# Router logits from the transposed residual in a decoder layer with 32 experts, the last tile in two halves

### What does this kernel compute?

```
h   = x + concat(attention(x), spatial_gating(x)) @ w_out     # 1024 tokens x 1024, float32
hn  = h * rsqrt(mean(h*h) + 1e-6) * norm_ffn_g                # second norm
g_logits = hn @ wg + bg      # 4 groups
e_logits = hn @ we + be      # 32 experts, 8 in a group
# best group, then the two best experts in it; gates by softmax
# every chosen expert: silu(hn @ w_gate) * (hn @ w_up) @ w_down, weighted, added to h
```

### What does the change do?

The transposed rows are now those of the residual sum `h`, before the norm. The gain `norm_ffn_g` is multiplied into the router's weights once, at the start, and the inverse root `rs2` is applied to the logits as they are taken from PSUM. The router weights are laid out by `(k p)` instead of `(p k)`, since `h` is not dealt as `hn2` is. In the last pass TensorE takes the logits of tile 6 at half, and transposes and multiplies the last tile in two halves of 512 columns. VectorE begins the choice for seven tiles during the last pass, with the last residual add between its parts, and makes the last tile's `hn2` after the choice. The store of that tile stands behind ScalarE's first weight split. Three scratch tiles change places.

```diff
-                 (router[:, :, 0:NG], router_group_w[0].rearrange("(p k) n -> p k n", p=P)),
-                 (router[:, :, NG:], router_expert_w[0].rearrange("(p k) n -> p k n", p=P)),
+                 (router[:, :, 0:NG], router_group_w[0].rearrange("(k p) n -> p k n", p=P)),
+                 (router[:, :, NG:], router_expert_w[0].rearrange("(k p) n -> p k n", p=P)),
+                 (gcol[:, :], norm_ffn_g.rearrange("l (k p) -> p (l k)", p=P)),
...
@@ ScalarE
+            def turned_copy(t):
+
                 act.wait_ge(h_turned, t + 1)
                 if t:
                     act.wait_ge(logits, t)
-                copy(hnT2[:, :, :], PS[1][:, :].rearrange("p (k n) -> p k n", n=P)).then_inc(hT_done, 1)
+                copy(hT2[:, :, :], PS[1][:, :].rearrange("p (k n) -> p k n", n=P)).then_inc(hT_done, 1)
+
+            def last_half(b):
+
+                act.wait_ge(h_turned, T + b)
+                act.wait_ge(logits, T - 1)
+                copy(hT2[:, 4 * b:4 * b + 4, :], bank(2 + b).rearrange("p (k n) -> p k n", n=P)).then_inc(hT_done, 1)
...
-                if step >= 6:
+                if step == 6:
                     second_norm(step)
-                norm_out(step)
+                if step < T - 1:
+                    turned_copy(step)
+                    norm_out(step)
+            last_half(0)
+            last_half(1)
+            second_norm(T - 1)
 
             def split_gate_up(i):
 
                 for c in range(GU):
                     if isinstance(i, int) and i == 0 and c == 1:
+                        norm_out(T - 1)
...
@@ VectorE
             def take_logits(t):
+                dve.wait_ge(rs2_ready, t + 1)
                 dve.wait_ge(logits, t + 1)
-                dve.tensor_tensor(lg[:, ORDER[t], :], bank(6 + t % 2)[:, 0:NG + NE], rbias[:, :], ALU.add).then_inc(lg_done, 1)
+                dve.scalar_tensor_tensor(out=lg[:, ORDER[t], :], in0=bank(6 + t % 2)[:, 0:NG + NE],
+                                         scalar=rs2[:, t:t + 1], in1=rbias[:, :], op0=ALU.mult, op1=ALU.add)\
+                    .then_inc(lg_done, 1)
...
             dve.wait_ge(small_in, 16 * len(SMALL))
+            dve.tensor_tensor(router[:, :, :], router[:, :, :],
+                              gcol[:, :].unsqueeze(2).broadcast_to([P, KD, NG + NE]), ALU.mult).then_inc(router_scaled, 1)
...
-                residual(t, b)
+                if step < T - 1:
+                    residual(t, b)
                 if step:
                     take_logits(step - 1)
-            second_norm(T - 1)
...
                                        pen[:, ts, :].unsqueeze(3).broadcast_to([P, size, NG, EG]), ALU.add))
+                between()
                 for m, r, oh in (("m1", "r1", oh1), ("m2", "r2", oh2)):
...
             dve.wait_ge(lg_done, T - 1)
-            top_two(slice(1, T), 1)
+            top_two(slice(1, T), 1, lambda: residual(T - 1, 1))
             take_logits(T - 1)
             dve.wait_ge(lg_done, T)
-            top_two(slice(0, 1), 2)
+            top_two(slice(0, 1), 2, lambda: None)
             dve.tensor_tensor(R8["dm"], R8["m2"], R8["m1"], ALU.subtract).then_inc(dm_ready, 1)
+            second_norm(T - 1)
...
@@ TensorE
-            for step in range(T):
+            for step in range(T - 1):
                 t, b = EARLY_OUT + step // 2, step % 2
                 if b == 0 and t + 1 < T:
                     turn_mixed(t + 1)
                 project_out(t, b)
                 if step:
                     router_logits(step - 1)
-                turn_normed(step)
-            router_logits(T - 1)
+                turn_summed(step)
+            project_out(T - 1, 1, range(0, 4))
+            router_logits(T - 2)
+            turn_last(0)
+            project_out(T - 1, 1, range(4, KD))
+            router_logits(T - 1, range(0, 4))
+            turn_last(1)
+            router_logits(T - 1, range(4, KD))
```

More of the change, by code:

```diff
@@ L128, in build @@
         rbias = const("rbias", [P, NG + NE], F32)
+        gcol = const("gcol", [P, KD], F32)
         posi = const("posi", [P, T], I32)
@@ L159, in build @@
         sq2 = place("sq2", [P, D], F32, at_gmix)
-        hnT2 = place("hnT2", [P, KD, P], F32, at_ln)
+        hT2 = place("hT2", [P, KD, P], F32, at_ln)
         lg = place("lg", [P, T, NG + NE], F32, at_sq)
@@ L248, in build @@
         W0 = C + 16 * KB
-        ev = place("ev", [P, T, NE], F32, W0 + 4 * KB)
-        rk = place("rk", [P, T, NE], F32, W0 + 5 * KB)
+        ev = place("ev", [P, T, NE], F32, A + 36 * KB)
+        rk = place("rk", [P, T, NE], F32, A + 37 * KB)
         hot_column = place("hot_column", [P, 2 * T, NT], BF16, W0 + 6 * KB)
@@ L254, in build @@
         hot_row = place("hot_row", [P, 2 * T, P], BF16, W0 + 10 * KB)
-        rk12 = place("rk12", [P, 2, T, NE], F32, A + 36 * KB)
-        cnt = place("cnt", [P, T, NE], BF16, W0 + 14 * KB)
+        rk12 = place("rk12", [P, 2, T, NE], F32, W0 + 4 * KB)
+        cnt = place("cnt", [P, T, NE], BF16, at_sq + 2 * KB)
         cmpt = place("cmpt", [P, OVER + 1, NE], F32, A + 58 * KB)
@@ L310, in build @@
                              "table_ready", "slots_ready"))
-        eid_ready, rtab, zeroed = sem("eid_ready"), sem("rtab"), sem("zeroed")
+        eid_ready, rtab, zeroed, router_scaled = sem("eid_ready"), sem("rtab"), sem("zeroed"), sem("router_scaled")
         ew_in = [sem(f"ew_in{c}") for c in range(CHUNKS)]
@@ L634, in _ @@
                 rstd(rs2[:, t:t + 1], ss2[:, t:t + 1], D).then_inc(rs2_ready, 1)
-            pool.wait_ge(h_turned, T)
+            pool.wait_ge(h_turned, T + 1)
             pool.memset(xg[0][:, :], 0.0).then_inc(zeroed, 1)
@@ L1191, in second_norm @@
                     dve.wait_ge(hn2_out[t % 2], 16 * (t // 2))
-                    dve.wait_ge(h_turned, t - 1)
                 dve.scalar_tensor_tensor(out=dealt_out(hn2[:, t % 2, :]), in0=in_order(h[:, ORDER[t], :]),
@@ L1219, in _, with top_two @@
             oh1, oh2 = oh12[:, 0], oh12[:, 1]
-            def top_two(ts, n):
+            def top_two(ts, n, between):
                 size = ts.stop - ts.start
@@ L1585, in early_out, with project_out @@
                 project_part(t, b, range(4 * part, 4 * part + 4), bank(4))
[L1587 to L1591, removed]
+            def project_out(t, b, kks=range(KD)):
+                if kks.start == 0:
+                    pe.wait_ge(mix_lo_done, t - EARLY_OUT + 1)
+                    pe.wait_ge(h_ready, 2 * t if t == EARLY_OUT else 2 * t - 1 + b)
+                project_part(t, b, kks, bank(4 + b))
             for u in range(2):
@@ L1616, in _, with turn_summed, turn_last, router_logits @@
                     values(H * T - 1)
-            def turn_normed(t):
-                pe.wait_ge(hn2_ready, t + 1)
+            def turn_summed(t):
+                pe.wait_ge(h_ready, 2 * t + 2)
                 if t:
                     pe.wait_ge(hT_done, t)
-                turn(PS[1][:, :], hn2[:, t % 2, :]).then_inc(h_turned, 1)
-            def router_logits(t):
-                pe.wait_ge(hT_done, t + 1)
+                turn(PS[1][:, :], h[:, ORDER[t], :]).then_inc(h_turned, 1)
+            def turn_last(b):
+                pe.wait_ge(h_ready, 2 * T - 1 + b)
+                pe.wait_ge(hT_done, T - 1)
+                turn(bank(2 + b), h[:, ORDER[T - 1], BANK * b:], 4).then_inc(h_turned, 1)
+            def router_logits(t, kks=range(KD)):
+                pe.wait_ge(hT_done, T + kks.start // 4 if t == T - 1 else t + 1)
                 if t == 0:
                     pe.wait_ge(o_done, H * T)
+                    pe.wait_ge(router_scaled, 1)
                 if t >= 2:
                     pe.wait_ge(lg_done, t - 1)
-                for b in range(KD):
-                    ins = pe.matmul(bank(6 + t % 2)[:, 0:NG + NE], hnT2[:, b, :], router[:, b, :],
+                for b in kks:
+                    ins = pe.matmul(bank(6 + t % 2)[:, 0:NG + NE], hT2[:, b, :], router[:, b, :],
                                     start=(b == 0), stop=(b == KD - 1))
-                ins.then_inc(logits, 1)
-            for step in range(T):
+                if kks.stop == KD:
+                    ins.then_inc(logits, 1)
+            for step in range(T - 1):
                 t, b = EARLY_OUT + step // 2, step % 2
```

### Where does the old version spend its time?

The page is one execution under the profiler, slowest core; times in us unless marked ns, Lnnn a source line. Parts: engine busy times, 40 slices in busy tenths (PEclk is TensorE's granted clock), DMA queues, the critical chain, the costliest instruction groups (busy, mean ns, idle before and its releaser), DMA issues.

```text
span 1220.9 us, 15188 instructions
## 1 busy us (share of the span) xinstructions
PE 1095.4 (90%) x5344; PEld 897.4 (73%) x5345; DVE 825.3 (68%) x797; ACT 666.8 (55%) x803; POOL 361.1 (30%) x450
## 2 busy tenths in 40 slices
PE   5999999969997899962899999999999999999930
PEld 4888888846885678862688888888888888888820
DVE  5422136665676443359489899888898898988826
ACT  5222122133675443232378778777787877878720
POOL 4038039930275433102021312222122112222110
PEclk9999999995998999985899999999999999999975
DMA  8211110030010010151699999999999999999729
GB/s 282 85 45 51 52 43 9 1 138 17 19 35 19 19 36 35 70 225 38 256 356 381 386 387 381 391 409 385 400 403 373 390 382 386 370 367 364 281 95 395
DMA packets 66572, 267.37 MB, mean 219 GB/s; under 512 B 15073, under 2 KB 15713, under 8 KB 49633
## 3 DMA queue, kind: packets, MB, share of 16 engines
q1 hardware_dynamic: 55584, 245.82, 52.6%
q0 software_dynamic: 9792, 16.80, 3.7%
q10 hardware_dynamic: 1152, 4.19, 0.8%
HBM read 259.96 MB, written 25.69 MB: 234 GB/s over the span
## 4 chain that ended last, share of the span: by engine, by line
PE 82%; DVE 7%; POOL 4%; ACT 2%; DMA 2%; issue 2%; POOLq 0%; SPq 0%; ACTq 0%; DVEq 0%
PE ps L1543 12%; PE ps L1545 12%; PE ps L1544 12%; PE ps L1696 10%; PE ps L1417 7%; PE ps L1701 5%; PE ps L1427 5%; PE ps L1429 5%; PE ps L1428 5%; PE ps L1508 4%; PE ps L1538 2%; POOL rp L575 1%; POOL inv L537 1%; DVE h L1408 1%; PE ps L1632 1%
## 5 line engine op out<-in xcount | busy, mean ns | idle before, releaser
L720 ACT ACTIVATE ew_hi<-ew_raw 128x2048 fp32r<-128x2048 f32 x198 | 374.2, 1914 | 74.6 <-DMA ew_raw<-in_expert_w_up 45.3
L1336 DVE TENSOR_TENSOR ew_lo<-ew_raw,ew_hi 128x2048 fp32r<-128x2048 f32 x132 | 296.2, 2288 | 31.0 <-ACT ew_hi L720 30.3
L1543 PE MATMUL ps<-ew_hi,xT_hi 128*128 128x512 f32 x528 | 210.6, 399 | 7.1 <-DVE ew_lo L1336 4.8
L1545 PE MATMUL ps<-ew_hi,xT_lo 128*128 128x512 f32 x528 | 207.2, 393 | 0.0
L1544 PE MATMUL ps<-ew_lo,xT_hi 128*128 128x512 f32 x528 | 206.8, 392 | 0.0
L1343 DVE TENSOR_TENSOR ew_lo<-ew_raw,ew_hi 128x2048 fp32r<-128x2048 f32 x66 | 150.0, 2291 | 23.6 <-ACT ew_hi L720 23.5
L659 POOL COPY idx<-slots 128x1 int32 (+1 forms) x33 | 42.0, 1273 | 291.7 <-ACT y L720 291.7
L1427 PE MATMUL ps<-w_hi,hn_lo 128*128 128x512 f32 x320 | 125.6, 393 | 0.8 <-DVE w_lo L1021 0.8
L1428 PE MATMUL ps<-w_lo,hn_hi 128*128 128x512 f32 x320 | 124.9, 390 | 0.0
L1429 PE MATMUL ps<-w_hi,hn_hi 128*128 128x512 f32 x320 | 124.8, 390 | 0.0
L1543 PEld LDWEIGHTS ps<-ew_hi,xT_hi 128*128 128x128 f32 x528 | 100.1, 190 | 27.6 <-issue 5.0
(11 more groups left out here) (255 smaller groups left out, 1867.4 us busy)
## 6 DMA issues: line engine op xcount, KB each, us to landing
ew_raw<-in_expert_w_gate SPq DMA_DIRECT2D x66, 1024.0 KB, 7.8
ew_raw<-in_expert_w_up SPq DMA_DIRECT2D x66, 1024.0 KB, 8.6
ew_raw<-in_expert_w_down SPq DMA_DIRECT2D x66, 1024.0 KB, 7.2
w_raw<-in_w_in SPq DMA_DIRECT2D x40, 256.0 KB, 2.7
yin<-expert_rows SPq DMA_DIRECT2D x8, 1024.0 KB, 12.2
xin<-in_x SPq DMA_DIRECT2D x8, 512.0 KB, 8.4
wo_raw<-in_w_out SPq DMA_DIRECT2D x1, 4096.0 KB, 12.9
h<-in_x SPq DMA_DIRECT2D x8, 512.0 KB, 3.4
```

The costliest lines, as they stand in the source:

```text
L720: return nc.scalar.activation(dst, src, ACT.Copy)
L1336: dve.tensor_tensor(ew_lo[:, c, :], ew_raw[:, c, :], ew_hi[:, c, :].bitcast(F32), ALU.subtract)\
L1543: pe.matmul(dst, hi, w_hi, start=first, stop=False)
L1545: return pe.matmul(dst, lo, w_hi, start=False, stop=last)
```

### What were the times without the change?

| what | value |
|---|---|
| median of 3 runs | 1223.02 us (1222.55, 1223.02, 1228.86) |
| profiled execution, its own time | 1222.74 us |
| span of the profiled execution | 1220.9 us |
| busy share TensorE / VectorE / ScalarE / GpSimd | 90% / 68% / 55% / 30% |
| 510 to 532 us: TensorE busy, granted clock | 22.00 of 22.00 us, 1.00 |
| 532 to 564 us: TensorE busy, granted clock; VectorE busy | 9.75 of 32.00 us, 0.59; 26.25 us |
| 564 to 576 us: TensorE busy, granted clock | 2.13 of 12.00 us, 0.50 |
| first 100 us: TensorE waits for a split projection weight (`w_lo`) | once, 0.8 us |
| GpSimd's mask, which waits for all small loads; TensorE's transpose of its result | starts at 35.03 us; 39.51 us |
| last store of `hn2`: issued; ScalarE's wait for it ends | 536.93 us; 545.69 us |

### Faster or slower?

Change in run time: -0.41%.

| | before | with the change |
|---|---|---|
| median of 20 runs | 1223.51 us (1221.31 to 1230.90) | 1220.28 us (1217.72 to 1226.11) |
| ratio of the times | | 0.9959, 95% interval 0.9946 to 0.9972 |
| profiled execution, own time and span | 1222.74 and 1220.9 us | 1221.19 and 1219.5 us |
| mean granted clock of that execution | 0.947 | 0.943 |

What follows compares the result with a forecast made beforehand. TensorE's output projection, then VectorE's chain through the choice of experts, were taken to set the time around the change. 2.65 us gained, about 0.45 us added for scaling: net 2.2 us, 1220.8 us predicted, range 1217.8 to 1223.5.

Steps and rivals of the forecast that it cites:

- the last residual add: VectorE, behind the last pass: waits a little for TensorE's end of pass at 534.25 us, ends at 535.15.
- the last logits would long be there: Last tile, by 540.1 us: after the residual only a copy, a square and a power, about 3 us.
- mostly hidden under the counting matmuls: Last norm, 1.96 us, ahead of the counts' copy in VectorE's order: copy begins at 546.5, not 545.85 us.
- The term that was too small: VectorE up to the copy of the counts: begins at 546.5 instead of 549.19 us, 2.65 us gained.
- The step that failed: Expert stage behind VectorE's chain: it waits for that chain, so what the chain gains, the end gains.
- a weak way to lose 1 us: Last normalised rows stored 10 us later, ScalarE's expert splits wait for that store; could give back 1 us.
- The scaling of the router weights: VectorE in the start, ahead of the weight split TensorE awaits: 288 columns, about 0.45 us added.
- The way to the other side: Start: gain's 4-byte load delays small loads some 8 us, about 4 us spare; 4 us stall, 1225 us.

Runs made afterwards that it cites:

- the algebra alone: Full change with the last pass whole, last tile transposed in one piece and its norm ahead of the choice; 1223.29 us, ratio 0.9986 to the kernel before.

### Why was the prediction right, and where it was mis-sized?

**The main cause.** The gain comes from the order of VectorE's work behind the last pass. Once the logits are made from the sum `h`, the last tile's square, power and norm need no longer stand ahead of the choice of experts. From the start of the last pass to the copy of the counts it was 22.58 us before and is 19.52 us now. With the algebra alone, norm still ahead of the choice, it was 22.64 us, so the new way to the logits is worth nothing by itself. With the norm put behind the choice it was 20.50 us (2.14 us gained). The halves and the choice begun during the pass bring the remaining 0.98 us.

**What the prediction said of that stretch was right.** It had the last residual add end 8.55 us after the start of the last pass; it ended after 8.49. It said that the last logits would long be there, and VectorE never waited for them. It said that the norm would be mostly hidden under the counting matmuls; the copy of the counts, which had 1.37 us of idle time ahead of it, now follows the norm with none.

**The term that was too small.** From the start of the last pass to the copy of the counts 2.65 us were to be gained, and 3.06 were. The norm was counted with its full duration of 1.96 us, where the next operation starts 1.82 us after the norm's start (534.94 to 536.76 before, 546.55 to 548.37 after); the rest is 0.14 us by which the choice goes on sooner after the residual add, and rounding.

**The step that failed: all behind the counts was taken as unmoved.** The forecast let the whole gain at the counts reach the first expert matmul unchanged. From the copy of the counts to the first expert matmul it was 26.62 us before and is 26.19 us now. Two things moved there, against each other. The store of the last normalised rows is now issued 19.7 us after the start of the last pass instead of 10.3 and lands 7.24 us after its issue, and ScalarE's splits and its exponential stand behind it, so VectorE's gates lost 0.53 us. The prediction named the late store as a weak way to lose 1 us. It reckoned with the longer last pass for the residual add alone, and not for the loads of the first expert's weights: they wait for the end of that pass, start 7.72 us after its beginning instead of 5.51, and the store lands among them. With the norm and the store behind the choice but the last pass whole, the loads started after 5.50 us, the store landed 2.6 us sooner after the start of the pass, and VectorE did not wait for the exponential at all. How much of the 0.53 us is due to the store and how much to the later loads was not separated.

Nor did the prediction see what that small delay does: VectorE's long weight splits (2.29 us each) then begin just after GpSimd has begun to issue the first gather instead of 0.5 us before, and the issue takes 1.32 us instead of 2.98. When the store was given room of its own, so that nothing waited for it, the issue took 2.98 us again and the first expert matmul came 0.41 us later, not earlier. When four useless operations of 0.2 us were then put ahead of the splits in that kernel, the issue took 1.32 us and the matmul came 0.20 us earlier.

The Trainium skill, SBUF — State Buffer, section "SBUF: two separate sides", says that VectorE and GpSimd share a pair of ports as an exclusive lock: of a VectorE operation with two inputs in SBUF and a GpSimd operation that reads SBUF, the one that starts first has it for its whole instruction, and the other waits. The splits have two inputs in SBUF, and the gather reads its row numbers there. In one direction this case's traces agree: with the store free the first split ended at 563.87 us (561.58 + 2.29), and the issue that began at 562.07 ended at 565.05, 1.19 us after it. In the other direction they do not: the first split of the full change began 0.23 us into the issue and took its usual 2.29 us, and the issue went on beside it to its end at 565.56 us. Which part of the issue needs the ports is not shown.

**The start.** The scaling of the router weights was to cost 0.45 us. It takes 0.45 us on VectorE, and the way from the copy of the turned mask weights to the next weight split grew from 7.59 to 7.94 us, 0.35 us. TensorE's waits for these splits came to 0.8 us before and to 0.6 to 1.4 us in the five kernels with the scaling, and the time from VectorE's copy of the turned mask weights to the start of the last pass grew from 486.63 to 486.94, 486.94 and 486.99 us in the three traces with the scaling that had a granted clock of 1.00 in 380 to 400 us. In one of these, the kernel with the store free, the copy itself came 0.34 us earlier than before, so that the last pass began only 0.02 us later; whether the change has a part in that is not shown. From the start of the last pass to the first expert matmul it was 49.20 us before and is 45.71 us now. Together: 49.20 - 45.71 - 0.35 = 3.1 us gained by the traces, against 2.2 forecast. The forecast time, 1220.8 us, lay 0.5 us from the median of 1220.28, and that is in part luck: it was worked out from a kernel before of 1223.02 us, where 20 runs gave 1223.51, and how far the medians lie apart also depends on how many runs of each kernel had a low clock.

**The way to the other side did not come true.** The new load of the gain was to hold the small loads back by some 8 us, a size that no row gave, and to cost the start 4 us. It landed 5.3 us after its issue, and GpSimd's mask, which waits for all small loads, started at 34.66 us, not later than the 35.03 us before.

**Why the ratio says 5 us.** At the same mean granted clock (0.946 or more) the full change is 3.1 us faster (1218.2 against 1221.34 us). Of the 35 runs of the kernel before 20 lie over 5 us above its quickest, with a mean granted clock of 0.940 or less, and of the 32 of the full change five. Three partial kernels were profiled in an execution 4.5 to 6.0 us above their quickest (1225.9, 1225.6 and 1223.9 us); all three had a granted clock of 0.74 at 380 to 400 us, in attention, in code that the change leaves alone. That this share of the ratio, about 2 us, is the change's doing is not shown. The kernel with the algebra alone, which gains nothing behind the last pass, also has few such runs (2 of 12).

### What carries over to other kernels?

Before an algebraic shortcut is priced, ask which engine's chain ends last: here the shorter way to the logits was free, and what paid was that the norm could leave its place in VectorE's order. Where a wait is left behind in a chain (here 1.4 us for the counts), put there what has to be done anyway, and check what the later result of it was holding up. When an engine with long operations starts just before GpSimd issues a DMA of its own, a fraction of a microsecond of order decides over more than one in that DMA: here 1.66 us of the issue, of which 0.2 to 0.4 us reached the first matmul.

### What did the runs show of the hardware?

- An indirect gather of 128 rows issued by GpSimd took 1.32 us to issue when it began 0.2 to 0.3 us ahead of a run of VectorE splits (three traces: 0.23 us ahead in the full change, 0.29 when repeated, 0.33 with the small operations), and 2.98 us when it began 0.5 us into the first of them (four traces), ending 1.19 us after that split. The split that began behind the issue was hardly held up: 2.29, 2.29 and 2.36 us, against 2.29 us in the other four traces.
- GpSimd's 128x1 index copy took 0.18 to 0.21 us where no split stood in its way. Where it began inside a split it ended 0.04 to 0.05 us after that split's end, and so took up to 1.39 us.
- A 512 KB store issued on ScalarE's queue while all six 1 MB loads of weights were still to land took 8.7 us (the kernel before). With three of the six still to land it took 7.24 us (the full change), with one 3.6 to 3.7 us, and the quickest of the other stores of the same size took 2.6 us.
- The mean granted clock of whole executions of the full change ranged from 0.939 to 0.949. Kernels that are alike in the first 40 us and in attention had 0.71 to 1.00 in 20 to 40 us and 0.74 to 1.00 in 380 to 400 us. In the full change the clock was at the lower of its two levels (0.50, 1.2 of 2.4 GHz) in 20 to 30 us, with a projection matmul every 0.43 us instead of every 0.23; the rest of the program came 1.9 us later than in the kernel before, more than half of what the change is worth. With 0.74 in attention, the way from 40 us to the last pass took 490.2 to 491.1 us, against 486.6 to 487.0 us in the other four traces.
